# Hybrid trunk step on eight cores: part of the first gate's sum on VectorE, weight blocks two places further ahead, channel sums on VectorE

### What is the reference?

```python
def modulation(cond, w, b):
    m = (jax.nn.silu(cond) @ w + b)[:, None, :]
    return jnp.split(m, 3, axis=-1)

def layer_norm(x, g, b):
    xf = x.astype(jnp.float32)
    mu = jnp.mean(xf, axis=-1, keepdims=True)
    xc = xf - mu
    var = jnp.mean(xc * xc, axis=-1, keepdims=True)
    return (xc * lax.rsqrt(var + EPS) * g.astype(jnp.float32) + b.astype(jnp.float32)).astype(x.dtype)

def conv_mixer(h, w_in, dw, dw_b, ln_g, ln_b, w_out):
    a, g, z = jnp.split(h @ w_in, 3, axis=-1)
    u = a * jax.nn.sigmoid(g)
    u = lax.conv_general_dilated(u, dw[:, None, :], window_strides=(1,),
                                 padding=[(CONV_K // 2, CONV_K // 2)],
                                 dimension_numbers=('NWC', 'WIO', 'NWC'),
                                 feature_group_count=CONV_WIDTH) + dw_b
    y = jax.nn.silu(layer_norm(u, ln_g, ln_b)) * jax.nn.silu(z)
    return y @ w_out

for layer in range(DEPTH):      # layer 0: attention mixer, layer 1: conv mixer
    shift, scale, gate = modulation(c, ada_w[layer], ada_b[layer])
    h = rms_norm(x, norm_g[layer]) * (1 + scale) + shift
    x = x + gate * mixer(h)
y = rms_norm(x, final_g)
```

### Which lines change?

Three things are altered. First, of the 16 blocks of the first gate, 12 (`d`) are no longer multiplied on TensorE: VectorE scales each by the partition's own conditioning value and adds it into `gate_sum`, and one step of TensorE with a matrix of ones (`sum`) adds up the partitions. PLAN is rearranged with it: the second layer's `a` blocks start later. Second, the first stage's `w` blocks stand two places further ahead in PLAN, and VectorE's `feed` comes at the end of an iteration for the next piece. Third, VectorE sums each four channel tiles into one before the mean and the variance, so TensorE does 4 products in place of 16 for each; the squares come in four parts. On ScalarE the copies of the cached keys (latent cores) now follow the first chunk's copies.

```diff
@@ -56,15 +56,19 @@
+
 PIECES, M_PER = 8, KT // 4
-PLAN = "m" * 8 + "wmmmm" * 6 + "waaw"
-PLAN += "w" + "waa" * 11
-PLAN += "wwwwa" * 4 + "wwwwawww" + "a"
-PLAN += "wa" * 18 + "w" * 7
+PLAN = "m" * 6 + "wmmmm" * 6 + "wmmaaw"
+PLAN += "aaw" + "dw" * 10 + "ddw"
+PLAN += "wwa" * 8 + "wwawwawwaw"
+PLAN += "wa" * 18 + "aw" * 3 + "w" * 4
 PLAN += "a" * 8 + "w" * 48 + "a" * 8 + "w" * 16
-A_SCALE1, A_END = KT, 4 * KT
-PLAN_COUNTS = {kind: PLAN.count(kind) for kind in "mwa"}
-assert PLAN_COUNTS == {"m": M_PER * PIECES, "w": W_UNITS, "a": A_END}, PLAN_COUNTS
+A_GATE0, D_GATE0 = 4, KT - 4
+PLAN_COUNTS = {kind: PLAN.count(kind) for kind in "mwad"}
+assert PLAN_COUNTS == {"m": M_PER * PIECES, "w": W_UNITS, "a": A_GATE0 + 3 * KT, "d": D_GATE0}, PLAN_COUNTS
+
+VEC_STEPS = [(i, "sum" if kind == "d" else kind) for i, kind in enumerate(PLAN)
+             if kind in "ma" or i == PLAN.rindex("d")]
@@ -76,13 +80,13 @@
-    return M_PER * (q + 1) if q < PIECES else M_PER * PIECES + KT * (q - PIECES + 1)
+    return M_PER * (q + 1) if q < PIECES else M_PER * PIECES + A_GATE0 + 1 + KT * (q - PIECES)
     place = [i for i, kind in enumerate(PLAN) if kind == "w"][u] if u < W_UNITS else len(PLAN)
-    return sum(kind != "w" for kind in PLAN[0:place])
+    return sum(i < place for i, _ in VEC_STEPS)
@@ -127,7 +131,7 @@
-    return (0, 2, n) if n < A_SCALE1 else (1, (1, 0, 2)[n // KT - 1], n % KT)
+    return (0, 2, n) if n < A_GATE0 else (1, (1, 0, 2)[(n - A_GATE0) // KT], (n - A_GATE0) % KT)
@@ -173,6 +177,9 @@
         h1 = sb("h1", [P, KT, P], F32, area)
+        area.close()
+        area = ExitStack()
+        gate_sum = sb("gate_sum", [P, D], F32, area)
         area.close()
...
@@ -215,6 +222,9 @@
         tmp = sb("tmp", [P, 2, N])
+        area = ExitStack()
+        sums = sb("channel_sums", [P, 4, P], F32, area)
+        area.close()
         pT = sb("probs_t", [P, 2, KEYS])
...
@@ -278,7 +288,7 @@
         W_LOADS = [i for i, kind in enumerate(PLAN) if kind == "w"]
-        VEC_LOADS = [(i, kind) for i, kind in enumerate(PLAN) if kind != "w"]
+        VEC_PLACES = [i for i, _ in VEC_STEPS]
...
@@ -326,17 +336,17 @@
                         old, n = by_slot[i - RAW]
-                        if old == "m":
-                            sp.wait_ge(vec_used, n + 1)
-                        elif old == "a":
-                            sp.wait_ge(vec_used, M_PER * PIECES + n + 1)
+                        if old == "d":
+                            sp.wait_ge(gate_used, n + 1)
+                        elif old != "w":
+                            sp.wait_ge(vec_used, VEC_PLACES.index(i - RAW) + 1)
                         else:
                         src = mods[n]
-                    elif kind == "a":
-                        layer, part, t = ada_of(n)
+                    elif kind != "w":
+                        layer, part, t = ada_of(n) if kind == "a" else (0, 2, A_GATE0 + n)
                         src = ada_w[layer, t * P:(t + 1) * P, part * D:(part + 1) * D]
@@ -397,17 +407,22 @@
                     done[0] += 1
-                    i, kind = VEC_LOADS[b]
+                    i, kind = VEC_STEPS[b]
                     q = next(q for q in range(VECTORS) if b < vector_end(q))
                         pe.wait_ge(vec_ready, q)
-                    pe.wait_ge(raw_in[i % RAW], 16 * (i // RAW + 1))
+                    if kind == "sum":
+                        pe.wait_ge(gate_used, D_GATE0)
+                    else:
+                        pe.wait_ge(raw_in[i % RAW], 16 * (i // RAW + 1))
                     for j in range(4):
+                        cols = slice(j * N, (j + 1) * N)
                         t = 4 * (b - start) + j if kind == "m" else b - start
-                        end = pe.matmul(vec_acc[REP * j:REP * (j + 1)], cs_cols[:, t], raw[:, i % RAW, j * N:(j + 1) * N],
+                        rows, block = (ones[:], gate_sum) if kind == "sum" else (cs_cols[:, t], raw[:, i % RAW])
+                        end = pe.matmul(vec_acc[REP * j:REP * (j + 1)], rows, block[:, cols],
                                         start=(b == start), stop=(b == vector_end(q) - 1))
@@ -649,11 +664,12 @@
-            def mean_over_channels(name, rows):
+            def mean_over_channels(name, ready):
                 bank = fill(name, 0)
-                for f in range(KT):
-                    end = pe.matmul(bank[:, 0:kd.out], mean[:], rows[:, f, 0:kd.out], start=(f == 0), stop=(f == KT - 1))
+                for j in range(4):
+                    pe.wait_ge(ready, j + 1)
+                    end = pe.matmul(bank[:, 0:kd.out], mean[:], sums[:, j, 0:kd.out], start=(j == 0), stop=(j == 3))
                 end.then_inc(side_ready, 1)
@@ -672,12 +688,10 @@
                     elif name == "mu":
-                        pe.wait_ge(conv_done, 4)
-                        mean_over_channels("mu", convT)
+                        mean_over_channels("mu", conv_done)
                     elif name == "var":
                         vectors(blocks_before(U_P) - 4)
-                        pe.wait_ge(var_in, 1)
-                        mean_over_channels("var", silu)
+                        mean_over_channels("var", squares_in)
                     elif name == "zt":
@@ -747,8 +761,22 @@
             feed(9)
+            act.wait_ge(h_ready, KT)
+
+            def store_k(i):
...
@@ -892,8 +904,10 @@
             act.wait_ge(centred, 1)
-            act.activation(silu[:, :, 0:kd.out], convT[:, :, 0:kd.out], ACT.Square)
-            act.drain().then_inc(var_in, 1)
+            for j in range(4):
+                act.activation(silu[:, 4 * j:4 * j + 4, 0:kd.out], convT[:, 4 * j:4 * j + 4, 0:kd.out], ACT.Square)\
+                    .then_inc(var_in, 1)
+            act.drain()
             root(2, ln_rstd[:, 0:kd.out])
...
@@ -937,6 +951,9 @@
                     at[0] += 1
+                    if PLAN[i] == "d":
+                        add_to_gate(i, at[3])
+                        at[3] += 1
                     if PLAN[i] != "w":
@@ -948,6 +965,17 @@
                                           ALU.subtract).then_inc(lo_ready, 1)
+
+            def add_to_gate(i, n):
+
+                block, factor = raw[:, i % RAW], cs[:, A_GATE0 + n:A_GATE0 + n + 1]
+                dve.wait_ge(raw_in[i % RAW], 16 * (i // RAW + 1))
+                if n == 0:
+                    dve.tensor_scalar(gate_sum[:], block, factor, None, ALU.mult).then_inc(gate_used, 1)
+                else:
+                    dve.drain()
+                    dve.scalar_tensor_tensor(out=gate_sum[:], in0=block, scalar=factor, in1=gate_sum[:], op0=ALU.mult,
+                                             op1=ALU.add).then_inc(gate_used, 1)
@@ -1021,7 +1049,6 @@
                 copies_to(g + 1)
-                feed(g)
                 bank = bank_of("mod", g)
@@ -1035,6 +1062,7 @@
                                       seq_hi[:, 0:kd.sets, f].bitcast(F32), ALU.subtract).then_inc(h_ready, 1)
+                feed(g + 1)
@@ -1176,6 +1204,11 @@
+            def sum_of_tiles(rows, j):
+
+                tiles = rows[:, 4 * j:4 * j + 4, 0:out].rearrange("p f t -> p t f")
+                return dve.tensor_reduce(sums[:, j, 0:out], tiles, mybir.AxisListType.X, ALU.add)
+
             def conv_tile(f):
@@ -1193,7 +1226,8 @@
                     dve.tensor_tensor(four, four, biased, ALU.add)
-                    dve.drain().then_inc(conv_done, 1)
+                    dve.drain()
+                    sum_of_tiles(convT, f // 4).then_inc(conv_done, 1)
@@ -1214,6 +1248,9 @@
             dve.drain().then_inc(centred, 1)
+            for j in range(4):
+                dve.wait_ge(var_in, j + 1)
+                sum_of_tiles(silu, j).then_inc(squares_in, 1)
             bank = bank_of("var", 0)
```

More of the change, by code:

```diff
@@ L209, in hybrid_trunk @@
         diag = sb("rstd_diag", [P, 2, P])
-        ones = sb("ones", [P, 1])
+        ones = sb("ones", [P, REP])
         mean = sb("minus_mean", [P, P])
@@ L235, in hybrid_trunk @@
         hi_ready = sem("w_hi_ready"); lo_ready = sem("w_lo_ready")
-        w_used = sem("w_used"); vec_used = sem("vec_used"); vec_ready = sem("vec_ready"); cs_ready = sem("cond_cols_ready")
+        w_used = sem("w_used"); vec_used = sem("vec_used"); gate_used = sem("gate_used"); vec_ready = sem("vec_ready"); cs_ready = sem("cond_cols_ready")
         picks_ready = sem("picks_ready")
@@ L249, in hybrid_trunk @@
         u_done = sem("u_done"); ut_ready = sem("u_t_ready"); conv_done = sem("conv_done"); zeroed = sem("zeroed")
-        centred = sem("centred"); var_in = sem("squares_of_conv"); ln_full = sem("ln_full"); lt_ready = sem("ln_tanh_ready")
+        centred = sem("centred"); var_in = sem("squares_of_conv"); squares_in = sem("squares_summed"); ln_full = sem("ln_full"); lt_ready = sem("ln_tanh_ready")
         y2_ready = sem("y2_ready")
@@ L318, in sync_program @@
             use = use_of(kd)
-            at = {"m": 0, "w": 0, "a": 0}
+            at = {"m": 0, "w": 0, "a": 0, "d": 0}
```

(10 more changed lines are left out.)

### What does the profiler show before the change?

How to read it: one execution, slowest core, us unless ns; L and a number is a source line. 1 busy time by engine, 2 the same in 40 slices (tenths; PEclk the granted TensorE clock), 3 DMA queues, 4 the chain that set the end, 5 groups by cost and what they waited for, 6 DMA issues and landing times.

```text
span 717.5 us, 7643 instructions; the slowest of 8 cores (618.8 to 717.5 us)
## 1 busy us (share of the span) xinstructions
PE 654.8 (91%) x2894; PEld 386.2 (54%) x2894; DVE 360.9 (50%) x523; ACT 227.6 (32%) x347; POOL 2.7 (0%) x6
## 2 busy tenths in 40 slices
PE   0787887889999999998999997999999999999994
PEld 0455554676665767765666665544444444553331
DVE  1134234451332588777656686403988988133103
ACT  2331122253332586665756673100000000141002
POOL 0000000000000000000000000000000000000001
PEclk9998898899999999999999999999999999999998
DMA  7999999939999999999989999899888888849921
GB/s 222 424 421 420 421 416 363 384 121 397 384 411 411 422 421 421 420 422 396 336 319 344 350 380 382 338 421 421 321 292 309 292 286 309 293 142 422 417 74 40
DMA packets 34622, 247.23 MB, mean 345 GB/s; under 512 B 4016, under 2 KB 4016, under 8 KB 4880
## 3 DMA queue, kind: packets, MB, share of 16 engines
q1 hardware_dynamic: 34576, 246.64, 88.2%
HBM read 245.92 MB, written 0.70 MB: 344 GB/s over the span
## 4 chain that ended last, share of the span: by engine, by line
PE 88%; DVE 5%; DMA 2%; issue 2%; ACT 1%; SPq 1%; DVEq 1%; ACTq 0%
PE acc L474 31%; PE vec_acc L410 12%; PE acc L479 10%; PE acc L480 9%; PE acc L481 9%; PE acc L436 3%; PE acc L437 3%; PE acc L438 3%; DVE w_lo L949 2%; PE side L606 2%; DMA w_raw<-in_mods 1%; PE side L586 1%; PE side L513 1%; PE side L492 1%; PE side L656 1%
## 5 line engine op out<-in xcount | busy, mean ns | idle before, releaser
L949 DVE TENSOR_TENSOR w_lo<-w_raw,w_hi 128x1024 fp32r<-128x1024 f32 x136 | 160.7, 1222 | 76.5 <-ACT w_hi L713 70.7
L474 PE MATMUL acc<-w_raw,h 128*128 128x512 f32 x384 | 166.0, 592 | 0.0
L713 ACT ACTIVATE w_hi<-w_raw 128x1024 fp32r<-128x1024 f32 x136 | 137.6, 1051 | 72.1 <-DMA w_raw<-in_weights 55.5
L474 PEld LDWEIGHTS acc<-w_raw,h 128*128 128x128 f32 x384 | 72.4, 190 | 88.5 <-issue 88.0
L410 PE MATMUL vec_acc<-w_raw,cond_cols 128*32 128x512 f32 x768 | 95.3, 609 | 21.3 <-DMA w_raw<-in_mods 20.6
L479 PE MATMUL acc<-w_hi,seq_hi 128*128 128x512 f32 x224 | 93.0, 415 | 3.7 <-ACT v L772 2.2
L480 PE MATMUL acc<-w_lo,seq_hi 128*128 128x512 f32 x224 | 88.3, 394 | 0.0
L481 PE MATMUL acc<-w_hi,seq_lo 128*128 128x512 f32 x224 | 88.3, 394 | 0.0
L479 PEld LDWEIGHTS acc<-w_hi,seq_hi 128*128 128x128 f32 x224 | 42.5, 190 | 33.8 <-issue 17.5
L474 PE MATMUL acc<-w_raw,y_t 128*86 128x512 f32 x128 | 56.1, 592 | 1.4 <-issue 1.4
L1188 DVE TENSOR_TENSOR products<-u_t,params 128x2666 f32<-128x2666 f32 x16 | 47.0, 2937 | 16.7 <-ACTq L886 15.6
(11 more groups left out here) (139 smaller groups left out, 516.2 us busy)
## 6 DMA issues: line engine op xcount, KB each, us to landing
w_raw<-in_weights SPq DMA_DIRECT2D x132, 1024.0 KB, 8.8
w_raw<-in_ada_w SPq DMA_DIRECT2D x64, 1024.0 KB, 8.1
w_raw<-in_mods SPq DMA_DIRECT2D x32, 1024.0 KB, 13.1
x_seq<-in_x_seq SPq DMA_DIRECT2D x2, 1024.0 KB, 6.8
bias<-in_biases SPq DMA_DIRECT2D x1, 1536.0 KB, 10.5
final_g<-in_final_g SPq DMA_DIRECT2D x1, 1024.0 KB, 14.9
cache_k_rows<-in_cache_k SPq DMA_DIRECT2D x1, 640.0 KB, 9.5
v<-in_cache_v SPq DMA_DIRECT2D x1, 640.0 KB, 6.0
```

The source lines that it names most:

```text
L474: end = pe.matmul(out, rows, half_of(raw, W_LOADS[u], n)[:, cols], start=(kt == 0), stop=(kt == KT - 1))
L713: act.activation(w_hi[:, hi_slot(n)], half_of(raw, i, n), ACT.Copy).then_inc(hi_ready, 1)
L949: dve.tensor_tensor(half_of(w_lo, i, n), half_of(raw, i, n), w_hi[:, hi_slot(n)].bitcast(F32), ALU.subtract).then_inc(lo_ready, 1)
```

### What were the times without the change?

| | |
|---|---|
| median of 3 runs | 720.92 us (716.87 to 722.58) |
| the profiled execution's own time | 719.27 us |
| its span (core 4, latent) | 717.5 us |
| context core (core 0) | 698.1 us |
| cores 2 and 6 (latent) | 713.6 and 714.2 us |
| TensorE busy on core 4 | 654.8 us (91%) |
| VectorE, ScalarE busy on core 4 | 360.9 us (50%), 227.6 us (32%) |
| TensorE busy on core 4 in each window of 20 us from 160 to 300 us | 20.00 us |
| DMA on core 0 (context) from 120 to 340 us | 420 to 421 GB/s |
| DMA moved on core 4 | 247.23 MB, mean 345 GB/s |
| chain that ended last, by engine | PE 88%, DVE 5%, DMA 2%, issue 2% |

### What happened to the run time?

Change in run time: -3.1%.

The changed kernel took 697.46 us (median of 4 runs, 695.28 to 698.43) beside 719.91 us for the kernel before: ratio 0.9685, 95% interval 0.9638 to 0.9732, 22.5 us less. 700 us was forecast, with a range of 690 to 711.

A forecast was written before the change was run, and what follows sets the result against it. TensorE was taken to bound the three latent cores, with the DMA close behind. Gains of 11 + 6 + 5 = 22 us from 720.9 gave 699 us; with the context core, 700 us was predicted, 8 in 10 between 690 and 711.

The forecast's parts named there:

- First stage: Latent cores' first stage: waits of 2.16 us per weight block go, DMA limits the cycle to 12.5 us; about 11 us gained.
- Gate: First layer's gate: twelve vector blocks at 0.91 us leave TensorE, one step comes; 10 us gained, less 4 us.
- The other half of the step: Gate: VectorE's twelve additions, 2.4 us each, 29 us in all, make some pieces late for TensorE.
- The strongest rival: Gate and first stage: additions delay low halves by 29 us, DMA swallows the first stage's gain; 735 us, slower 0.05.
- The 4 us taken off: Gate: deduction for late VectorE pieces and for more second-layer scale blocks between units 20 and 35, where the DMA is full.
- Channel sums: TensorE's two groups of 3.70 and 3.80 us shrink to a quarter, 5.6 us less on the path; counted as 5 us.
- The context core: Core of 698.1 us span, DMA bound for its first 340 us: gains less, may end beside the latent cores at 700.

### Why was the prediction right, and in which steps it was off?

**What the gain is made of.** On a latent core three parts add up: the first stage, the gate, the channel sums. With one part left out of the change the kernel took 704.6 us (both changes of the first stage undone), 714.4 us (the 12 gate blocks multiplied on TensorE again) and 706.5 us (channel sums on TensorE again), against 697.5 and 698.4 us for the full change in two measurements and 720 to 721 us before. By the length of the stage that each alters, as the mean of the three latent cores, they are worth 6 to 8 us, 14.2 us and 5.4 us, and the rest of the change between the first stage and the second layer, above all the new order of the blocks, takes 4.1 us back. That is 22 to 24 us; the kernel gained 22.5. The main cause is the gate, 13 to 14 us: 12 steps left an engine which was busy almost without a gap.

**First stage, forecast 11 us, measured 6 to 8 (9.3 on core 4).** In this stage TensorE multiplies four `m` blocks and then a pair of weight blocks, again and again; the forecast was that the 2.16 us waits ahead of the pairs go and that a cycle then lasts as long as the DMA takes for five blocks, 12.5 us. Both hold between the first and the last pair. VectorE's waits fell from 17.3 to 3.7 us on core 4, waits for the DMA rose from 20.6 to 31.0 us, and the six cycles between the start and the last pair lasted 12.4 to 12.5 us each on average, on every latent core. With each `m` block loaded only by half they lasted 10.6 us and the stage ended 12.9 us earlier, so the DMA is the limit there. VectorE's old order is enough to cause the old waits: with it alone put back, all 17.3 us were there again, though the blocks still landed earlier. One term was mis-sized. The six cycles were to give 8.4 us and gave 7.5 on average, but the last two weight blocks were to give up to 2.16 us and gave nothing, because the last pair waits 2.19 us for its low half after the change as it did before.

What made the old cycle longer than the DMA's was not the wait alone but TensorE's clock behind it, which the forecast left out. On core 4, in the kernel before, products behind the 2.16 us wait ran for some 3.5 us at the lower granted clock (1.2 GHz), a record of 0.63 us in place of 0.39, and the pair took 77.00 - 69.80 = 7.20 us; at 2.4 GHz it takes 5.57 us:

```profile
69.80 0.50 PE L436 MATMUL acc<-w_hi,seq_hi 128*128 128x512 f32 x1 [2.16 <-DVE w_lo L949]
...
71.40 0.63 PE L438 MATMUL acc<-w_hi,seq_lo 128*128 128x512 f32 x1
...
77.00 0.95 PE L492 MATMUL side<-pick_sum,vector_rows 128*128 128x1 f32 x8
```

One cycle on core 2 had the same wait and no such stretch, and lasted 130.31 - 118.06 = 12.25 us, less than the DMA's 12.5:

```profile
118.06 0.95 PE L492 MATMUL side<-pick_sum,vector_rows 128*128 128x1 f32 x8
...
124.73 0.50 PE L436 MATMUL acc<-w_hi,seq_hi 128*128 128x512 f32 x1 [2.16 <-DVE w_lo L949]
...
130.31 0.95 PE L492 MATMUL side<-pick_sum,vector_rows 128*128 128x1 f32 x8
```

On core 4 seven of the eight pairs were slow before and three after. That is about 6.5 us of its 9.3; the waits themselves fell by only 3.2 us in sum. A slow pair after the change:

```profile
78.07 1.58 PE L425 MATMUL vec_acc<-w_raw,cond_cols 128*32 128x512 f32 x8 [1.42 <-DMA w_raw<-in_mods]
79.58 0.80 PE L451 MATMUL acc<-w_hi,seq_hi 128*128 128x512 f32 x1
80.17 0.63 PE L452 MATMUL acc<-w_lo,seq_hi 128*128 128x512 f32 x1
```

How many cycles have such a stretch differs between cores and executions of the same kernel.

**The DMA's rate.** The stream held 417 to 423 GB/s wherever it set the pace. The Trainium skill, DMA: Bandwidth & Descriptors, section "Where 436 GB/s comes from", puts the ceiling of the SBUF side at 435 GB/s, and for loads from HBM the limit of a core at about 358 GB/s, half of what a stack gives. The trace stays under the first and lies well above the second, and the measurement decides. Only one core of each pair streams here (core 1 moved 0 GB/s from 20 us on), so no run shows what two streaming cores of a pair get.

**Gate, forecast 10 us less 4 us, measured 14.2 us less 4.1.** Here the mechanism was right and a term was mis-sized: a step of TensorE was priced at 0.91 us, a quarter of a run of four, but alone between two units it costs 1.23 us (6.67 us for a unit with a gate block; 5.44 us for a unit right behind another). Ten of the 12 steps stood alone, the last two were a pair of which one place went to the step over the row sum: 12.3 + 0.9 us, an estimate from these rows, and the stretch of the timeline that holds the steps was 13.0, 13.1 and 13.1 us shorter on the three latent cores. The last 1.1 us of 14.2 lie behind it, where single cores differ by 3 to 4 us either way, so they may be chance.

The other half of the step, that VectorE's additions make pieces late, did not happen. An addition took 2.35 us, close to the 2.4 that were estimated, and VectorE stayed idle for 18 us between 160 and 240 us. TensorE waited 7.2 us for low halves from 160 us on against 5.8 before (core 4), but with the gate blocks on TensorE again and no addition at all it waited 9.1, and 6.4 and 6.8 us on cores 2 and 6, so these waits come with the new order of the blocks. The strongest rival, that each addition delays the next low half by its whole length, 29 us in all, is refuted by the same figures.

The 4 us taken off were right in sum, but not for the late pieces. With the gate blocks back on TensorE both kernels multiply the same 48 vector blocks there, up to the last run of eight ahead of the second layer, in 36 groups before and in 44 with the new order. In the kernel before, a unit with a pair of blocks took 7.56 us:

```profile
200.70 1.93 PE L410 MATMUL vec_acc<-w_raw,cond_cols 128*32 128x512 f32 x16
...
208.26 1.92 PE L410 MATMUL vec_acc<-w_raw,cond_cols 128*32 128x512 f32 x16
```

So a pair costs 2.12 us and two single blocks 2.46. Eight groups more make 2.7 us by that, an estimate, and the longer waits for low halves 2.6 us on average over the latent cores. Together they more than cover the 4.1 us; what gives the difference back was not traced, nor was the effect of the DMA near its full rate separated.

**Channel sums, forecast 5 us, measured 5.4.** TensorE's sums over the channels, 3.70 and 3.80 us before, took 1.02 and 1.12 us once VectorE had added four tiles into one, both on TensorE's path on a latent core. With the sums alone put back, the stretch from the second layer's first product to the last projection was 186.9 us on average in place of 181.6.

**The context core.** The forecast said that the core which works on the context tokens gains less, since the DMA sets its pace, and may end beside the latent ones. It does: 698.1 to 693.2 us of span, beside 689.1 to 692.7. By its first product of the second layer it had gained only 2.1 us (413.06 to 410.93), because the same number of blocks must have passed the ring by then, at about 420 GB/s in either kernel. In between it was up to 17 us ahead (ScalarE's first tanh of the gate path at 208.70 in place of 225.95 us), since seven fewer blocks stand before that point in the new order, 7 x 2.49 = 17.4 us; all of that had to be paid back. In the second layer it waits for VectorE's convolution, 21.8 us before and 24.1 us after, so the smaller group of products for the mean starts later there, by the sums that VectorE now makes:

```profile
599.01 0.79 PE L672 MATMUL side<-channel_sums,minus_mean 128*128 128x128 f32 x2 [24.07 <-DVE channel_sums L1210]
```

This core now stands at the end together with the latent ones, so more work taken off the latent cores alone would hardly shorten the kernel.

**What stays open.** Whole kernels with one part undone lost more than the altered stage shows: 8 to 9 us for 5.4 with the channel sums back, 16 to 17 us for 14.2 with the gate back. The time is that of the latest of four cores, so lateness of one counts in full, but that is not all of it: over all executions a latent core's span was 693.3 us on average with the full change and 700.9 us with the channel sums back, 7.6 us more. In the profile with the channel sums back two latent cores were already some 4 us late at the end of the first stage, where the two kernels do the same work, and their granted clock there was lower (0.87 from 60 to 100 us on core 2, 0.96 with the full change). One core was as late in the repeat of the full change (141.9 us, granted clock 0.91 there), so the lateness does not need the edit. Whether the edit makes it more frequent was not settled.

### What carries over to other kernels?

Moving a step from a full engine to one with idle time pays the step's price where it stands, which for a lone step between other work is more than its share in a run of equal steps. Before a wait is counted as a gain, price the stream behind it, and the clock behind the wait: here the DMA took back 10.4 of 13.6 us of removed waits in one stage, the clock gave about 6.5 us on the same core, and on the core that the stream paces throughout, a new order of the blocks gave a lead of 17 us in the middle and 2 us at the end. With several cores in parallel, check that the next slowest one gains too; it caps the result.

### What did the runs show of the hardware?

A sum over four tiles, read with a stride, costs VectorE more per element than a long sum over adjacent ones. The groups of core 4 from 560 to 625 us, then of core 0 from 550 to 600 us:

```profile
L1223 DVE TENSOR_REDUCE conv_t<-products 128x86 f32<-128x2666 f32 x4 | 11.7, 2930 | 0.3
...
L1210 DVE TENSOR_REDUCE channel_sums<-ln_silu 128x86 f32<-128x344 f32 x4 | 2.8, 763 | 0.6 <-ACT ln_silu L908 0.6
```

```profile
L1223 DVE TENSOR_REDUCE conv_t<-products 128x128 f32<-128x3968 f32 x5 | 21.4, 4286 | 0.4
...
L1210 DVE TENSOR_REDUCE channel_sums<-conv_t 128x128 f32<-128x512 f32 x2 | 2.0, 1024 | 0.1
```

2930 / 2666 = 1.1 ns per element for adjacent ones, 763 / 344 = 2.2 ns with the stride. Much of the second is a fixed cost per instruction: from 344 to 512 elements the time rises by 261 ns, 1.6 ns per added element, and from 2666 to 3968 adjacent ones by 1356 ns, 1.0 ns. The strided sums are also short, of four elements against 31, and no run separates the two.

The first gate block, scaled but not added, took little over half the time of the others, which also read the running sum, on core 4 (140 to 240 us):

```profile
L977 DVE SCALAR_TENSOR_TENSOR gate_sum<-w_raw,cond_silu,gate_sum 128x2048 f32<-128x2048 f32 x11 | 25.9, 2352 | 1.0
...
L974 DVE TENSOR_SCALAR gate_sum<-w_raw,cond_silu 128x2048 f32<-128x2048 f32 x1 | 1.3, 1287 | 0.2 <-issue 0.2
```

The Trainium skill, VectorE: DVE Perf Modes, section "Mode 2×_2P — use both read ports for one tensor", says that float32 with one tensor operand in SBUF runs at twice the rate, since both read ports serve it, and that two tensors can't. The trace agrees: 0.63 and 1.15 ns per element.
